# Recurrent stage of a two-layer latent backbone: three reorderings in one change

## The chip, the cores and the metric

One Trainium2 chip. The kernel runs on all 8 cores, each core has one of the 8 batch rows (2048 latent tokens of width 1024 and 256 context tokens) and shares nothing with the others. The metric is the device time in microseconds of the slowest core.

## The reference

Two layers over x (2048 x 1024 per core). The even layer has four differential attention heads beside four bidirectional HGRN2 heads, the odd layer a chunked spatial-gating branch beside a short gated convolution. What the change touches is the recurrent mixer of the even layer, the even layer's output projection, and the modulation rows that come from the conditioning:

```python
def step(S, inp):                      # one chunk of 64 tokens, per head, forward and flipped
    qb, kb, vb, gb = inp
    G = jnp.cumsum(gb, axis=2)
    ...
    o = einsum('bhts,bhsv->bhtv', A, vb) + einsum('bhtk,bhkv->bhtv', qb * exp(G), S)
    S_new = exp(G_last)[..., None] * S + einsum('bhsk,bhsv->bhkv', kb * exp(G_last - G), vb)
    return S_new, o
...
shift, scale, gate = adaln(c[:, None, :], ada_w, ada_b)   # silu(c) @ ada_w + ada_b, split in three
...
y = concatenate([attn_out(o_al) * silu(pl[3]), hgrn_out(o_bl) * silu(pl[8])], axis=-1)
x_new = x + gate * matmul(y, w_out)
```

## The kernel before

Each engine has one program, written out in order: first adaLN rows, then the input projection of the attention part, then attention (16 blocks of 512 queries, head by head), then the recurrent stage (`pe_hgrn`, `act_hgrn`, `dve_hgrn`, `pool_hgrn`), then the joint tail (`*_tail`: output projection of layer 0, residual, norm and first mixer of layer 1, tile by tile of 128 tokens) and at last the convolution branch with the output projection of layer 1 (`*_conv`). The engines synchronise by semaphores; each runs its own queue strictly in order, so an instruction that waits holds everything that stands behind it on that engine.

The recurrent stage handles 20 pairs, five for each of four heads: pair p of a head is one block of the forward scan and one block of the backward scan, 512 tokens each, 256 in pair 0 (the context). Step s runs from -2 to 21. The order of a step is a written list for each engine, `HGRN_STEP`; every name in it stands for one kind of work, on the pair that `step_events` assigns:

- f: the forget-gate projection of pair s+2 on TensorE (`f_ahead` and `f_last`, one direction each, 8 matmuls, L785), whose Exp on ScalarE (L879, the first work of a ScalarE step), Ln (L926), Exp (L931) and Ln (lf, L939, the last work of a ScalarE step) belong to pair s+1.
- scan (VectorE L1065, both directions), M (decays at chunk middles, ScalarE L949 and L953), sub (GpSimd L1100), E (four Exp on ScalarE, L890 and L894), kg (GpSimd L1108, keys times decay) and qg (VectorE L1043) of pair s.
- T (transposes of kg, TensorE L802, copied by ScalarE L916), A (TensorE L813, VectorE L1010), and the state updates U0 and U1 (TensorE L833, VectorE L1030, eight multiply-adds in a row of each direction, then GpSimd L1126) of pair s-1.
- O, X, Y, fin: output blocks in steps whose number is 1 or 2 modulo 5 (from 6 on) and in steps 20 and 21: O is TensorE L846 and L852 and a square on ScalarE (L978); X and Y are the sums of squares SS of the two outputs (TensorE L871, ScalarE L984 and L986); fin is VectorE L1070 and GpSimd L1114. In steps 0 and 4 modulo 5 and in step 1, X and Y are instead two q projections (TensorE L793, ScalarE L965).
- ada: a piece of the adaLN matrix for the later rows (TensorE L860, 16 matmuls with one column, ScalarE L969 copies two columns out, GpSimd L116 then loads the next piece); mods: the transposed result, which is stored and read back as broadcast rows, `gate_bc` among them.
- v: value projections (TensorE L765, VectorE L1001), one tile each, in steps -2 to 2.

PSUM has eight banks. f uses bank 0 or 1 by its direction, T, ada and mods bank 1, q and SS bank 0, A and the decays banks 2 and 3, U banks 4 and 5, O and v banks 6 and 7. `HgrnUses` walks TensorE's order and gives each use the counts of `full` and `free` to wait for.

At the end of the stage (step 18), GpSimd's queue issues `load_wo0` (the even output weights, cast on the way to bf16) and `load_wC`; the SP queue (`sp_joint`) issues the first two x tiles, broadcast rows and constants. In the tail, tile t's projection (L1232) is multiplied by the gate (L1329, twice), the x tile is added (L1333), ScalarE squares it (L1291), GpSimd forms the root (L1378, L1380), VectorE scales (L1351), GpSimd shifts (L1384), TensorE transposes (L1275); for tile t-2 follow the projections (L1258), Gelu (L1299, L1303), the norm (VectorE L1359, L1361, GpSimd L1391, VectorE L1365), and the spatial mix of tile t-3 (L1249). `sp_tail` issues the load of x tile t+2 (L1199) and the store of tile t (L1200).

Of the kernel before, what the change touches and what calls it, by code (L numbers as in the profile page):

```python
# [11 lines left out]
D = 1024  # L12
# [559 lines left out]
ADA_STEPS = tuple(range(2, 18))  # L572
# [18 lines left out]
def pair_groups(p):  # L591
# [4 lines left out]
V_STEP = (-2, -2, -2, -1, -1, -1, -1, 0, 0, 0, 0, 1, 1, 1, 1, 2, 2, 2)  # L596

HGRN_STEP = {
# [3 lines left out]
    "pool": ("sub", "U0", "kg", "load", "ada", "U1", "fin"),  # L602
# [24 lines left out]
def step_events(name, s):  # L627

    a = {"f": s + 1, "ln": s + 1, "exp": s + 1, "lf": s + 1, "f_ahead": s + 2, "f_last": s + 2,
         "T": s - 1, "A": s - 1, "U0": s - 1, "U1": s - 1}.get(name, s)  # L630
    if name in ("f", "ln", "exp", "lf", "scan", "M", "sub", "E", "kg", "qg", "T", "A"):
        if 0 <= a < N_PAIRS and (name not in ("qg", "A") or a % 5):
            yield name, a, 0
    elif name in ("f_ahead", "f_last"):
        if 0 <= a < N_PAIRS:
            yield "f", a, 1 if name == "f_ahead" else 0
    elif name == "load":
        yield name, s, 0
# [35 lines left out]
class HgrnUses:  # L674
# [222 lines left out]
def act_hgrn(k):  # L897
# [3 lines left out]
    for what, a, i in hgrn_order("act"):  # L901
# [15 lines left out]
        elif what == "f":  # L917
            if a == 0:
                w.wait_ge(s["oneB"], 1)
            for d in (1, 0):  # L920
                act_sigma_exp(k, of, a, d)
        elif what == "ln":
            for d in (1, 0):
                sg = k.sig[par][d][:, 0:nt]
                w.wait_ge(s["free%d" % of["f", a, d].bank], of["f", a, d].after)
                act.activation(out=sg, in_=sg, func=AF.Ln, bias=k.oneB[:, 0:1]).then_inc(s["sg_ln"], 1)  # L926
        elif what == "exp":
            for d in (1, 0):
                sg = k.sig[par][d][:, 0:nt]
                w.wait_ge(s["sg_ln"], 2 * a + 2 - d)  # L930
                act.activation(out=sg, in_=sg, func=AF.Exp, scale=-1.0).then_inc(s["sg"], 1)  # L931
        elif what == "lf":
# [4 lines left out]
            for d in range(2):  # L937
                w.wait_ge(s["sg"], 2 * a + 2 - d)
# [50 lines left out]
def dve_hgrn(k):  # L989
# [5 lines left out]
    for what, a, i in hgrn_order("dve"):  # L995
# [70 lines left out]
        elif what == "fin":  # L1066
# [3 lines left out]
            dve.scalar_tensor_tensor(out=o1, in0=k.bank(u.bank), scalar=k.hgT[:, 0:1], in1=k.ors[n % 2], op0=ALU.mult, op1=ALU.mult).then_inc(s["free%d" % u.bank], 1)  # L1070


def pool_hgrn(k):
# [3 lines left out]
    for what, a, i in hgrn_order("pool"):  # L1077
# [3 lines left out]
        if what == "load":  # L1081
# [5 lines left out]
            if a == N_PAIRS - 2:  # L1087
# [3 lines left out]
                u = of["ada", len(ADA_STEPS) - 1, 0]  # L1091
                w.wait_ge(s["full%d" % u.bank], u.full)
                load_wo0(k)
# [34 lines left out]


def load_wo0(k):  # L1130
    for lo, hi in ((0, 6), (6, 8)):
        k.pool.dma_start(out=k.o_wos[lo // 6], in_=k.ewout_d[lo * 128:hi * 128, :].rearrange("(c p) n -> p c n", p=128)).then_inc(k.s["wo0"], 16)
# [44 lines left out]
def sp_joint(k):  # L1177
    sp, w, s = k.sp, k.w["sp"], k.s
    w.wait_ge(s["sg"], 2 * N_PAIRS)
    for t in range(2):  # L1180
        sp.dma_start(out=k.o_xt[t], in_=k.x_d[t * 128:(t + 1) * 128, :]).then_inc(s["oxt%d" % t], 16)
    w.wait_ge(s["kg"], 2 * N_PAIRS)
# [4 lines left out]
    sp.dma_start(out=k.vgS, in_=k.vg_d.partition_broadcast(128)).then_inc(s["cconst"], 16)  # L1187
    w.wait_ge(s["fin"], 16)
    sp.dma_start(out=k.gate_bc[1], in_=k.mods_d[0, 3 * D:4 * D].partition_broadcast(128)).then_inc(s["gate_bc1"], 16)


def sp_tail(k):
# [3 lines left out]
    for t in range(N_TILES):  # L1196
        w.wait_ge(s["xnew"], t + 1)
# [23 lines left out]
def pe_tail(k):  # L1221
# [57 lines left out]
def act_tail(k):  # L1279
# [3 lines left out]
    for t in range(N_TILES + 3):  # L1283
# [6 lines left out]
        if t < N_TILES:  # L1290
            sq = act.activation(out=k.xm[t % 2], in_=k.xnew[t % 3], func=AF.Square, accum_out=k.t_stat[:, 0, t:t + 1])  # L1291
            w.at(sq, s["xnew"], t + 1)
# [24 lines left out]
def dve_tail(k):  # L1317
    dve, w, s = k.dve, k.w["dve"], k.s
    us = TailUses(k.bk["dve"])
    for t in range(N_TILES + 3):  # L1320
        if t < N_TILES:
            for n in range(2):
                u = us.o[t][n]
                w.wait_ge(s["gate_bc"], 16)
# [4 lines left out]
                dve.tensor_tensor(out=k.xnew[t % 3][:, n * 512:(n + 1) * 512], in0=k.bank(u.bank), in1=k.gate_bc[0][:, n * 512:(n + 1) * 512], op=ALU.mult).then_inc(s["free%d" % u.bank], 1)  # L1329
            w.wait_ge(s["oxt%d" % (t % 2)], 16 * (t // 2 + 1))  # L1330
            for u in us.o[t]:
                w.wait_ge(s["free%d" % u.bank], u.after)
            dve.tensor_tensor(out=k.xnew[t % 3], in0=k.xnew[t % 3], in1=k.o_xt[t % 2], op=ALU.add).then_inc(s["xnew"], 1)  # L1333
# [133 lines left out]
def dve_conv(k):  # L1467
# [3 lines left out]
    for n in range(17):  # L1471
# [66 lines left out]
def lay_out(k, nc):  # L1538
# [134 lines left out]
    AR.f32(2 * D)  # L1673
# [189 lines left out]
```

## Time and profile before

| | |
|---|---|
| median of 3 runs | 1223.04 us (1217.96 to 1281.01) |
| the profiled execution | 1221.21 us, its slowest core (core 4) spans 1220.2 us |
| spans of the cores | 1213.4 to 1220.2 us |
| granted TensorE clock, mean of a core | 0.938 to 0.946 |
| busy, share of the span | PE 82%, DVE 53%, ACT 54%, POOL 39% |

The span runs from the first to the last instruction of core 4; 1.0 us of the execution lie around it. A row of the timeline gives start, duration, engine, line, operation and in brackets the idle time before it with its releaser. PEclk is the granted clock as a share of 2.4 GHz; 0.5 is 1.2 GHz.

### The profile page before, as it was taken

Reading aid. Unit: us, or ns where it says so; the run is one execution under the profiler, and the core shown is the slowest. Engines: PE = TensorE matmul, PEld = TensorE weight load, DVE = VectorE, ACT = ScalarE, POOL = GpSimd, SP = SyncE. Lnnn points to the kernel's source line nnn. Section 1 sums busy time; section 2 is a strip of 40 time slices with the busy share of each in tenths; the row PEclk is TensorE's granted clock in tenths of the full one; section 3 lists DMA queues with packets and bytes.
Section 4 is the critical chain, followed back from the end, with each engine's and each line's share of the span. In section 5 each row is a group of like instructions: output and inputs, shape, how many; then the busy total and the mean of one; then the engine's idle time right before and its main releaser. Section 6 shows DMA issues by size and latency. Waiting matters only on the chain.

```text
span 1220.2 us, 21554 instructions; the slowest of 8 cores (1213.4 to 1220.2 us)
## 1 busy us (share of the span) xinstructions
PE 1001.7 (82%) x7381; PEld 527.7 (43%) x7453; DVE 640.7 (53%) x1387; ACT 659.8 (54%) x967; POOL 472.8 (39%) x477
## 2 busy tenths in 40 slices
PE   1579999999999999987665756636788887899998
PEld 0234554565555555433333333314344443344443
DVE  3349896234433444134656666583576675355343
ACT  1146666999999998444466575752334333322200
POOL 2269995111101111113556566573444443222100
PEclk9899999999999999998787997967799998999999
DMA  9971210700000000201422422139633234320167
GB/s 201 165 145 52 70 35 1 122 2 1 2 16 1 2 1 2 35 1 18 61 35 30 67 36 35 19 81 179 179 98 105 77 97 121 69 69 19 69 207 276
DMA packets 44701, 85.55 MB, mean 70 GB/s; under 512 B 4752, under 2 KB 29488, under 8 KB 43440
## 3 DMA queue, kind: packets, MB, share of 16 engines
q0 software_dynamic: 27600, 31.46, 17.7%
q1 hardware_dynamic: 16992, 52.69, 13.8%
q8 instruction: 61, 1.00, 0.3%
q14 instruction: 48, 0.39, 0.1%
HBM read 98.81 MB, written 16.79 MB: 95 GB/s over the span
## 4 chain that ended last, share of the span: by engine, by line
PE 64%; DVE 10%; issue 9%; ACT 7%; DMA 5%; POOL 3%; another core or an unknown queue 0%; DVEq 0%; ACTq 0%; POOLq 0%; SPq 0%
PE psum L464 13%; PE psum L1426 9%; PE psum L428 7%; PE psum L1435 5%; PE psum L785 4%; PE psum L1258 4%; DMA arena<-ada_w 3%; DVE arena L1065 3%; PE psum L765 3%; PE psum L775 2%; PE psum L272 2%; PE psum L275 2%; PE psum L1232 2%; PE psum L286 2%; DMA arena<-x 2%
## 5 line engine op out<-in xcount | busy, mean ns | idle before, releaser
L479 ACT ACTIVATE arena<-psum 128x1024 bf16<-128x1024 f32 x288 | 266.0, 1105 | 8.1 <-PE psum L464 8.0
L464 PE MATMUL psum<-arena 128*128 128x129 bf16 x2304 | 184.1, 222 | 8.3 <-DVE arena L499 6.1
L464 PEld LDWEIGHTS psum<-arena 128*128 128x128 bf16 x2304 | 131.7, 98 | 77.0 <-issue 62.0
L785 PE MATMUL psum<-arena 128*128 128x512 bf16 (+1 forms) x306 | 79.2, 410 | 50.4 <-ACT arena L969 41.0
L428 PE MATMUL psum<-arena 64*128 64x512 bf16 x576 | 112.5, 388 | 2.0 <-DVE arena L351 1.2
L1426 PE MATMUL psum<-arena 128*128 128x512 bf16 x502 | 111.8, 383 | 0.5
L1030 DVE SCALAR_TENSOR_TENSOR arena<-arena,psum 128x128 f32<-128x128 f32 x272 | 73.3, 340 | 73.2 <-PE psum L833 72.3
L552 POOL TENSOR_TENSOR arena<-arena 128x4 f32<-128x4 f32 x16 | 16.1, 1008 | 216.9 <-DVE arena L521 216.9
L1258 PE MATMUL psum<-arena 128*128 128x512 bf16 x382 | 88.9, 390 | 0.3 <-issue 0.2
L1126 POOL TENSOR_TENSOR arena<-arena 128x512 bf16<-128x512 f32 x64 | 69.0, 1098 | 50.9 <-DVE arena L1030 50.9
L1426 PEld LDWEIGHTS psum<-arena 128*128 128x128 bf16 x512 | 50.5, 99 | 61.4 <-issue 2.3
L1291 ACT ACTIVATE arena<-arena 128x1024 bf16<-128x1024 f32 x16 | 16.9, 1057 | 101.8 <-DVE arena L1333 101.8
L785 PEld LDWEIGHTS psum<-arena 128*128 128x128 bf16 x320 | 32.5, 109 | 86.1 <-issue 63.3
L1232 PE MATMUL psum<-arena 128*128 128x512 bf16 x241 | 58.7, 398 | 5.1 <-POOL arena L1114 4.4
L1100 POOL TENSOR_TENSOR arena<-arena 128x256 f32<-128x256 f32 (+3 forms) x40 | 22.5, 583 | 102.9 <-ACT arena L949 102.9
L1521 POOL TENSOR_TENSOR arena<-arena 128x512 bf16<-128x512 f32 x16 | 25.7, 1609 | 92.4 <-DVE arena L1493 92.4
L1065 DVE TENSOR_TENSOR_SCAN arena<-arena 128x512 f32<-128x512 f32 (+1 forms) x40 | 57.3, 1472 | 0.3
L1258 PEld LDWEIGHTS psum<-arena 128*128 128x128 bf16 x384 | 38.0, 100 | 44.5 <-issue 5.1
L377 POOL TENSOR_TENSOR arena<-arena 128x1024 bf16<-128x1024 f32 x18 | 42.3, 2353 | 38.0 <-DVE arena L327 37.8
L389 POOL TENSOR_TENSOR arena<-arena 128x16 f32<-128x16 f32 (+1 forms) x18 | 50.0, 2776 | 15.8 <-DVE arena L344 15.8
L1435 PE MATMUL psum<-arena 128*128 128x512 bf16 x251 | 55.2, 379 | 0.3
L499 DVE COPY arena<-psum 128x390 f32<-128x390 f32 (+1 forms) x48 | 21.9, 512 | 63.1 <-PE psum L464 63.1
(183 smaller groups left out, 1847.6 us busy)
## 6 DMA issues: line engine op xcount, KB each, us to landing
arena<-x SPq DMA_DIRECT2D x32, 512.0 KB, 4.3
out<-arena SPq DMA_DIRECT2D x32, 512.0 KB, 4.9
arena<-ada_w POOLq DMA_DIRECT2D x16, 512.0 KB, 5.7
arena<-out SPq DMA_DIRECT2D x16, 512.0 KB, 5.2
arena<-ada_w POOLq DMA_DIRECT2D x4, 1024.0 KB, 31.3
arena<-even_w_A POOLq DMA_DIRECT2D x4, 1024.0 KB, 58.2
arena<-odd_w_D POOLq DMA_DIRECT2D x4, 1024.0 KB, 12.4
arena<-odd_w_out SPq DMA_DIRECT2D x8, 512.0 KB, 3.7
```

The lines of the kernel that those rows point to most:

```text
L389: pool.tensor_tensor(out=k.qrs[t % 2][:, lo:16], in0=k.qss[t % 2][:, lo:16], in1=k.mh[:, lo:16], op=ALU.pow).then_inc(s["qrs"], 1)
L428: mm = pe.matmul(k.bank(3 + 2 * (g % 2) + m), lhsT=k.qkT[rows, 4 + b // 4, j * 128:(j + 1) * 128], rhs=k.qkT[rows, b // 4, q0:q0 + 512], s ...
L464: mm = pe.matmul(acc_of(k, m, t)[:, 0:129], lhsT=k.Et[g % 3][:, m * 512 + t * 128:m * 512 + (t + 1) * 128], rhs=k.vaug[:, j, b // 4, 0:129 ...
L479: e = act.activation(out=k.Et[g % 3], in_=k.psum[:, 3 + 2 * (g % 2):5 + 2 * (g % 2), :].rearrange("p b n -> p (b n)"), func=AF.Exp)
L785: mm = pe.matmul(k.bank(u.bank)[:, 0:nt], lhsT=k.wB[h % 2][:, 1 + i, c, :], rhs=k.hT[:, c, t0:t0 + nt], start=(c == 0), stop=(c == 7))
L1030: dve.scalar_tensor_tensor(out=k.Vin[d][:, cn % 8, :], in0=k.Vin[d][:, c % 8, :], scalar=m_of(k, a, d, c), in1=pu, op0=ALU.mult, op1=ALU.a ...
L1065: dve.tensor_tensor_scan(out=H, data0=k.smask[:, 0:nt], data1=H, initial=first, op0=ALU.mult, op1=ALU.add).then_inc(s["G"], 1)
L1126: pool.tensor_tensor(out=k.Smid[d][:, c0 - 4:c0, :], in0=k.Vin[d][:, c0 % 8:c0 % 8 + 4, :], in1=m_of(k, a, d, c0, 4).unsqueeze(2).to_broad ...
L1232: mm = pe.matmul(k.bank(u.bank), lhsT=k.yT[:, c, t * 128:(t + 1) * 128], rhs=k.o_wo[c][:, n * 512:(n + 1) * 512], start=(c == 0), stop=(c ...
L1258: mm = pe.matmul(k.bank(u.bank), lhsT=k.h1[:, c, i * 128:(i + 1) * 128], rhs=k.wC[:, g, c, :], start=(c == 0), stop=(c == 7))
L1426: mm = pe.matmul(k.bank(u.bank), lhsT=k.wD[j][:, g, c, :], rhs=k.h1[:, c, b * 512:(b + 1) * 512], start=(c == 0), stop=(c == 7))
L1435: mm = pe.matmul(k.bank(u.bank), lhsT=k.yT[:, c, i * 128:(i + 1) * 128], rhs=k.o_wo[c][:, n * 512:(n + 1) * 512], start=(c == 0), stop=(c ...
```

## The change

It does several things in the recurrent stage and at the seam to the tail.

1. The order of the step lists is changed: on TensorE, O comes first and both f projections come behind U1 ("both gate products of a step behind the second updates"); ada stands ahead of X. On ScalarE, O and X move forward (O ahead of T, X behind M). On VectorE qg comes ahead of U1. On GpSimd kg comes ahead of U0. Direction 0 of f comes first instead of direction 1.
2. ada and mods use banks 6 and 7 (the output banks) in place of bank 1; two ada pieces are done in each of eight steps, and none in an output step. The two q projections of a step, and the two SS, use different banks (0 and 1).
3. The gate of layer 0's residual goes into the weights: eight chunks of `even_w_out` are loaded in f32 by the SP queue into three staging buffers (`o_stg`), and VectorE multiplies each by `gate_bc[0]` into bf16 (`wo`, three in step 19, three in step 20, two in step 21). The tail then adds x directly to the projection in PSUM (L1329 alone, L1333 is gone), and its first tile waits for each chunk. `load_wo0` is gone, the first x tiles are issued after the last kg and have their own place.
4. The value projections are shifted a little among steps -2 to 2.

```diff
-ADA_STEPS = tuple(range(2, 18))
+ADA_STEPS = (3, 3, 4, 4, 5, 5, 8, 8, 9, 9, 10, 10, 13, 13, 14, 14)
...
-V_STEP = (-2, -2, -2, -1, -1, -1, -1, 0, 0, 0, 0, 1, 1, 1, 1, 2, 2, 2)
+V_STEP = (-2, -2, -1, -1, -1, 0, 0, 0, 0, 0, 1, 1, 1, 1, 1, 2, 2, 2)
...
-    "pe": ("T", "A", "O", "U0", "X", "ada", "mods", "f_ahead", "Y", "U1", "f_last", "v"),
-    "act": ("f", "ln", "T", "M", "exp", "O", "E", "ada", "mods", "X", "Y", "lf"),
-    "dve": ("mods", "scan", "A", "U0", "U1", "qg", "fin", "v"),
-    "pool": ("sub", "U0", "kg", "load", "ada", "U1", "fin"),
+    "pe": ("O", "T", "A", "ada", "mods", "X", "U0", "Y", "U1", "f_ahead", "f_last", "v"),
+    "act": ("f", "ln", "O", "T", "M", "X", "exp", "E", "ada", "mods", "Y", "lf"),
+    "dve": ("mods", "scan", "A", "U0", "qg", "U1", "fin", "v", "wo"),
+    "pool": ("sub", "kg", "U0", "load", "ada", "U1", "fin"),
...
+    elif name == "wo":
+        for c in range(8):
+            if s == N_PAIRS - 1 + c // 3:
+                yield "wo", c, 0
...
-        elif what in ("T", "ada", "mods"):
+        elif what == "T":
             self.of[what, a, i] = bk.take(1)
-        elif what in ("q", "SS"):
-            self.of[what, a, i] = bk.take(0)
+        elif what in ("ada", "mods"):
+            self.of[what, a, i] = bk.take(6 + a % 2)
+        elif what == "q":
+            self.of[what, a, i] = bk.take(0 if i in (1, 2) else 1)
+        elif what == "SS":
+            self.of[what, a, i] = bk.take(self.of["n", a, i] % 2)
...
+        elif what == "wo":
+            w.wait_ge(s["gate_bc"], 16)
+            w.wait_ge(s["wos%d" % (a % 3)], 16 * (a // 3 + 1))
+            dve.tensor_tensor(out=k.o_wo[a], in0=k.o_stg[a % 3], in1=k.gate_bc[0], op=ALU.mult).then_inc(s["wo0"], 1)
...
     w.wait_ge(s["sg"], 2 * N_PAIRS)
+    for c in range(3):
+        sp.dma_start(out=k.o_stg[c], in_=k.ewout_d[c * 128:(c + 1) * 128, :]).then_inc(s["wos%d" % c], 16)
+    w.wait_ge(s["kg"], 2 * N_PAIRS)
     for t in range(2):
         sp.dma_start(out=k.o_xt[t], in_=k.x_d[t * 128:(t + 1) * 128, :]).then_inc(s["oxt%d" % t], 16)
-    w.wait_ge(s["kg"], 2 * N_PAIRS)
...
+    for c in range(3, 8):
+        w.wait_ge(s["wo0"], c - 2)
+        sp.dma_start(out=k.o_stg[c % 3], in_=k.ewout_d[c * 128:(c + 1) * 128, :]).then_inc(s["wos%d" % (c % 3)], 16)
...
-    w.wait_ge(s["wo0"], 32)
...
+                    w.at(mm, s["wo0"], c + 1)
...
-                dve.tensor_tensor(out=k.xnew[t % 3][:, n * 512:(n + 1) * 512], in0=k.bank(u.bank), in1=k.gate_bc[0][:, n * 512:(n + 1) * 512], op=ALU.mult).then_inc(s["free%d" % u.bank], 1)
...
-            dve.tensor_tensor(out=k.xnew[t % 3], in0=k.xnew[t % 3], in1=k.o_xt[t % 2], op=ALU.add).then_inc(s["xnew"], 1)
+                dve.tensor_tensor(out=k.xnew[t % 3][:, n * 512:(n + 1) * 512], in0=k.bank(u.bank), in1=k.o_xt[t % 2][:, n * 512:(n + 1) * 512], op=ALU.add).then_inc(s["free%d" % u.bank], 1)
```

## Rows read from the trace of the kernel before

**Rows 1.** Busy time by stage: stretch, length, engines' busy us, PEclk, DMA share, GB/s.

```profile
686.00:757.20 71.20, 45.64 (x433) 25.89 (x436) 46.00 (x101) 47.59 (x94) 45.02 (x46) 0.88 0.30 38
...
846.80:1019.50 172.70, 145.68 (x783) 70.24 (x797) 114.61 (x181) 58.41 (x97) 73.62 (x72) 0.95 0.39 108
```

**Rows 2.** ScalarE's waits in 686 to 757 us: us in total, times, longest.

```profile
ACT arena L965 <- PE psum L793: 8.4, 2, 5.1
ACT arena L949 <- DVE arena L1065: 6.5, 3, 3.1
ACT arena L984 <- PE psum L871: 3.4, 2, 1.7
ACT arena L879 <- POOL arena L1108: 1.8, 1, 1.8
ACT arena L879 <- PE psum L785: 1.7, 3, 0.8
```

**Rows 3.** ScalarE's waits in 510 to 812 us, the two largest of Rows 2.

```profile
ACT arena L965 <- PE psum L793: 30.7, 8, 5.1
...
ACT arena L984 <- PE psum L871: 14.0, 6, 4.2
```

**Rows 4.** Timeline of step 14.

```profile
734.23 2.04 POOL L1126 TENSOR_TENSOR arena<-arena 128x512 bf16<-128x512 f32 x2 [0.99 <-DVE arena L1030]
...
736.23 2.50 POOL L1108 TENSOR_TENSOR arena<-arena 128x512 bf16<-128x512 f32 x2
...
738.87 0.38 ACT L879 ACTIVATE arena<-psum 128x256 f32<-128x256 f32 x1 [1.84 <-POOL arena L1108]
...
741.72 2.57 DVE L1065 TENSOR_TENSOR_SCAN arena<-arena 128x512 f32<-128x512 f32 x2
...
748.08 2.93 PE L785 MATMUL psum<-arena 128*128 128x512 bf16 x8 [2.94 <-ACT arena L969]
...
750.80 2.58 PE L793 MATMUL psum<-arena 128*128 128x512 bf16 x8
...
753.47 0.58 ACT L965 COPY arena<-psum 128x512 f32<-128x512 f32 x1 [5.07 <-PE psum L793]
...
753.99 2.15 DVE L1030 SCALAR_TENSOR_TENSOR arena<-arena,psum 128x128 f32<-128x128 f32 x8 [6.45 <-PE psum L833]
754.20 1.89 PE L785 MATMUL psum<-arena 128*128 128x512 bf16 x7 [0.49 <-ACT arena L965]
754.95 0.58 ACT L879 ACTIVATE arena<-psum 128x512 f32<-128x512 f32 x1
```

**Rows 5.** Timeline of step 11, TensorE's output block.

```profile
699.93 0.63 PE L852 MATMUL psum<-arena 128*128 128x64 bf16 x16 [1.68 <-POOL arena L1126]
```

**Rows 6.** Timeline of one tile in the tail.

```profile
917.31 0.43 SPq L1200 DMA_DIRECT2D out<-arena  x1
...
925.50 1.28 DVE L1329 TENSOR_TENSOR arena<-psum,arena 128x512 f32<-128x512 f32 x2
925.73 0.38 PE L1249 MATMUL psum<-arena 128*128 128x128 bf16 x4 [1.56 <-DVE arena L1365]
...
926.89 1.23 DVE L1333 TENSOR_TENSOR arena<-arena 128x1024 f32<-128x1024 f32 x1
...
928.55 0.43 SPq L1200 DMA_DIRECT2D out<-arena  x1
```

**Rows 7.** DMA of 840 to 844 us, by queue: packets, MB, share.

```profile
q0 software_dynamic: 30, 0.74, 108.9%
q1 hardware_dynamic: 30, 0.00, 1.1%
```

**Rows 8.** DMA issues at 824.7 and 854.5 us: KB, us to landing; then TensorE's first tail matmuls.

```profile
arena<-v_gain SPq DMA_DIRECT2D x1, 256.0 KB, 40.0
...
arena<-x SPq DMA_DIRECT2D x1, 512.0 KB, 14.8
...
846.78 9.02 PE L1232 MATMUL psum<-arena 128*128 128x512 bf16 x31 [4.39 <-POOL arena L1114]
```

More of the change, by code:

```diff
@@ L635, in step_events @@
         if 0 <= a < N_PAIRS:
-            yield "f", a, 1 if name == "f_ahead" else 0
+            yield "f", a, 0 if name == "f_ahead" else 1
     elif name == "load":
@@ L919, in act_hgrn @@
                 w.wait_ge(s["oneB"], 1)
-            for d in (1, 0):
+            for d in range(2):
                 act_sigma_exp(k, of, a, d)
         elif what == "ln":
-            for d in (1, 0):
+            for d in range(2):
                 sg = k.sig[par][d][:, 0:nt]
@@ L927, in act_hgrn @@
         elif what == "exp":
-            for d in (1, 0):
+            for d in range(2):
                 sg = k.sig[par][d][:, 0:nt]
-                w.wait_ge(s["sg_ln"], 2 * a + 2 - d)
+                w.wait_ge(s["sg_ln"], 2 * a + d + 1)
                 act.activation(out=sg, in_=sg, func=AF.Exp, scale=-1.0).then_inc(s["sg"], 1)
@@ L937, in act_hgrn @@
             for d in range(2):
-                w.wait_ge(s["sg"], 2 * a + 2 - d)
+                w.wait_ge(s["sg"], 2 * a + d + 1)
                 act.activation(out=k.Hb[par][:, d, 1:1 + nt], in_=k.sig[par][d][:, 0:nt], func=AF.Ln, scale=k.lbv[:, 2, d, h:h + 1], bias=k.oneB[:, 0:1]).then_inc(s["lf"], 1)
@@ L1090, in pool_hgrn @@
                     w.wait_ge(s["full%d" % u.bank], u.full)
-                u = of["ada", len(ADA_STEPS) - 1, 0]
-                w.wait_ge(s["full%d" % u.bank], u.full)
-                load_wo0(k)
                 load_wC(k)
@@ L1126, in pool_hgrn @@
                 pool.tensor_tensor(out=k.Smid[d][:, c0 - 4:c0, :], in0=k.Vin[d][:, c0 % 8:c0 % 8 + 4, :], in1=m_of(k, a, d, c0, 4).unsqueeze(2).to_broadcast([128, 4, 128]), op=ALU.mult).then_inc(s["Smid%d" % d], 1)
-def load_wo0(k):
-    for lo, hi in ((0, 6), (6, 8)):
-        k.pool.dma_start(out=k.o_wos[lo // 6], in_=k.ewout_d[lo * 128:hi * 128, :].rearrange("(c p) n -> p c n", p=128)).then_inc(k.s["wo0"], 16)
 def load_wC(k):
@@ L1187, in sp_joint @@
     sp.dma_start(out=k.vgS, in_=k.vg_d.partition_broadcast(128)).then_inc(s["cconst"], 16)
+    for c in range(3, 8):
+        w.wait_ge(s["wo0"], c - 2)
+        sp.dma_start(out=k.o_stg[c % 3], in_=k.ewout_d[c * 128:(c + 1) * 128, :]).then_inc(s["wos%d" % (c % 3)], 16)
     w.wait_ge(s["fin"], 16)
-    sp.dma_start(out=k.gate_bc[1], in_=k.mods_d[0, 3 * D:4 * D].partition_broadcast(128)).then_inc(s["gate_bc1"], 16)
+    sp.dma_start(out=k.gate_bc[1], in_=k.mods_d[0, 3 * D:4 * D].partition_broadcast(128)).then_inc(s["gate_bc"], 16)
 def sp_tail(k):
@@ L1196, in sp_tail @@
     for t in range(N_TILES):
-        w.wait_ge(s["xnew"], t + 1)
+        for u in us.o[t]:
+            w.wait_ge(s["free%d" % u.bank], u.after)
         if t + 2 < N_TILES:
@@ L1201, in sp_tail @@
     for c in range(8):
-        if c >= 3:
+        if c < 3:
+            w.wait_ge(s["wo0"], 8)
+        else:
             w.wait_ge(s["wo1"], c - 2)
@@ L1290, in act_tail @@
         if t < N_TILES:
+            w.wait_ge(s["free%d" % us.o[t][0].bank], us.o[t][0].after)
             sq = act.activation(out=k.xm[t % 2], in_=k.xnew[t % 3], func=AF.Square, accum_out=k.t_stat[:, 0, t:t + 1])
-            w.at(sq, s["xnew"], t + 1)
+            w.at(sq, s["free%d" % us.o[t][1].bank], us.o[t][1].after)
             sq.then_inc(s["t_sum"], 1)
@@ L1323, in dve_tail @@
                 u = us.o[t][n]
-                w.wait_ge(s["gate_bc"], 16)
+                w.wait_ge(s["oxt%d" % (t % 2)], 16 * (t // 2 + 1))
                 if t >= 3:
@@ L1495, in dve_conv @@
             c = n - 2
-            w.wait_ge(s["gate_bc1"], 16)
-            w.wait_ge(s["wos%d" % (c % 3)], 16 * (c // 3 + 1))
+            w.wait_ge(s["gate_bc"], 32)
+            w.wait_ge(s["wos%d" % (c % 3)], 16 * (len(range(c % 3, 8, 3)) + c // 3 + 1))
             dve.scalar_tensor_tensor(out=k.o_wo[c], in0=k.o_stg[c % 3], scalar=0.5 if c < 4 else 1.0, in1=k.gate_bc[1], op0=ALU.mult, op1=ALU.mult).then_inc(s["wo1"], 1)
@@ L1637, in lay_out @@
     k.wC = AR.bf16(3, 8, 512)
-    STG = AR.top
     k.o_stg = [AR.f32(D) for _ in range(3)]
     assert AR.top <= 4 * NT
-    AR.top = STG
-    k.o_xt = [AR.f32(D) for _ in range(2)]
     AR.top = 0
@@ L1650, in lay_out @@
     assert AR.top <= WB
+    k.o_wo = []
     AR.top = WB
-    k.o_wos = [AR.bf16(6, D)]
+    k.o_wo += [AR.bf16(D) for _ in range(6)]
     AR.top = W2
-    k.o_wos.append(AR.bf16(2, D))
-    k.o_wo = [k.o_wos[c // 6][:, c % 6, :] for c in range(8)]
+    k.o_wo += [AR.bf16(D) for _ in range(2)]
     AR.top = MISC
@@ L1672, in lay_out @@
     AR.top = SG
-    AR.f32(2 * D)
+    k.o_xt = [AR.f32(D) for _ in range(2)]
     k.bc1 = AR.f32(2 * D)
```

3 lines of the change are left out of this document (removed).

## Prediction

> **What bounds the kernel now.** I began with the busy times by stage [rows 1]. The change touches two of them. For the recurrent stage I take one head, steps 10 to 14 (686 to 757 us, 71.2 us): no engine is full, TensorE and ScalarE are busy 45.6 and 47.6 us [rows 1]. So a chain that runs through several in-order queues sets the time, and the next view is who waits. ScalarE's five largest waits in this head are 21.8 us together [rows 2]. ScalarE has the most work there and every step passes through its list from f to lf, so what ends its waits sets the pace. The largest wait is for the second q projection (8.4 us in two), then the scan (6.5), the second sum of squares (3.4), kg (1.8) and f (1.7). The same two waits on Y come to 30.7 and 14.0 us over the whole stage [rows 3].
>
> Step 14 shows where the largest comes from [rows 4]. TensorE stands 2.94 us at f_ahead until ScalarE has emptied ada's bank, because both use bank 1; ScalarE copies it only behind its four Exp. f_ahead then runs at a lower clock (8 matmuls in 2.93 us, where the next f has 7 in 1.89), Y stands behind it, and ScalarE waits 5.07 us for Y. At the start of the step ScalarE had waited 1.84 us for kg, which had stood behind U0's 2.04 us on GpSimd. The step lasts from 738.87 to 754.95, 16.1 us.
>
> The tail (847 to 1019 us) looks like TensorE, 146 of 173 us [rows 1]. One tile shows otherwise [rows 6]: tiles follow each other by 11.24 us (928.55 less 917.31), and in each TensorE stands 1.56 us until VectorE has the normalised values. The loop is VectorE L1329 (1.28), L1333 (1.23), ScalarE's square, the root on GpSimd, L1351, L1384 and L1391 on GpSimd, L1365, and L1329 again, with no slack: L1333 begins 1.39 us after L1329 began.
>
> **The change part by part.**
>
> *Banks and the order of ada, X and Y.* With ada in bank 6 or 7 and Y in the other bank than X, neither has to wait for ScalarE, and Y no longer stands behind f_ahead. The waits for Y and for kg go: 8.4 + 3.4 + 1.8 = 13.6 us a head [rows 2]. kg now stands ahead of U0, so its 1.84 us is what goes at the start of step 14 [rows 4]. U0 in turn comes up to 2.5 us later on GpSimd, kg's length; the last multiply-adds of U1 wait for that, and behind them fin and the next scan. I put that at 1.1 us a head, since the scan is waited for anyway [rows 2]; if the whole 2.5 us came through in each of four steps it would be 10.
>
> *f behind U1.* TensorE's f now waits for U1, which waits for VectorE's U0, and so for the scan. U0 is eight multiply-adds, 2.15 us, and it stands behind A and the scan, 2.57 us in step 14 [rows 4]. By my working through the lists f_ahead starts some 7 us after a ScalarE step begins and f_last ends 10.5 to 13 us after, against ScalarE's steps of 10 to 15 us. In the two output steps there is room. In the other three f_last is 1 to 2 us late. Today's waits for f are 1.7 us a head [rows 2]; I add 2.5. If both f run as the slow one of step 14 (2.93 us, nearly 6 for both [rows 4]), 2 to 3 us more in each of these three steps.
>
> *O first.* In the steps 1 modulo 5 the output block needs the last decayed states of the pair before, from GpSimd. TensorE waited 1.68 us for them in step 11 [rows 5], with transposes already issued. Now T stands behind O, and on ScalarE the square stands ahead of T and M. ScalarE would stand 3 us there instead of 1.2 for the scan: I add 1.7, between nothing and 4. In the other output step everything that O needs is old. Sum of what comes back: 1.1 + 2.5 + 1.7 = 5.3; bounds 0 and 20.
>
> A head thus takes 71.2 - 13.6 + 5.3 = 62.9 us, 8.3 less. Heads 1 and 2 are whole; of head 3 three of five steps count, of head 0 about the same, since its first steps are held by the value projections whose work remains. That makes 3.3 heads, 27 us. A check from the other side: the two waits for Y over the stage are 44.7 us [rows 3], 3.8 times those of this head (11.8), so 3.3 is careful.
>
> *Two ada pieces in a step.* The pieces stay 16. They leave the fullest steps, and the loads (0.9 us of GpSimd each) go two at a time behind kg. ScalarE's copies are 0.16 us each. Nothing, cover being ScalarE's Exps; half a microsecond a step if not.
>
> *Qg ahead of U1, direction 0 first, values shifted.* These rearrange work within steps whose sum stays. Nothing, plus or minus 3 us.
>
> *Weights times gate.* Eight multiplications of 128 x 1024 on VectorE. The nearest row is L1333, f32, the same size: 1.23 us [rows 6], so 10 us of VectorE in steps 19 to 21, where VectorE has idle time but a strict order. The first three stand ahead of A and U0 of step 20; TensorE's O of that step comes first, so I put them at 1 us. The next three stand ahead of the last fin. They hold the end back only if their chunks are late. Chunks 3 to 5 are issued by the SP queue behind x tiles, broadcast rows and constants, while the 3 MB load for the odd layer runs in the other queue. In 840 to 844 us the two queues passed 30 packets each, 0.74 MB against practically none [rows 7]: one large packet of 24 KB (0.74 MB by 30) goes for each small one of the SP queue. A 256 KB row that was issued in that time took 40 us to land, an x tile somewhat later 14.8 [rows 8]. The change softens this: `load_wo0` no longer stands ahead of the 3 MB load, which therefore ends earlier, by my reckoning at about 832 us of the old clock instead of 860, and chunks 0 to 2 come before it. Then some 2.3 MB of x, rows and constants must pass before chunk 3. I expect chunks 3 to 5 at about 844 to 847; VectorE holds the last two fin for 5 us, TensorE's first tail matmul (846.78 [rows 8]) is late by as much. Bounds: 0 (landed in time) and 25 (as late as the 40 us row). Chunks 6 and 7 add nothing that I can name beyond 1.5 us.
>
> The Trainium skill, "DMA: Bandwidth & Descriptors", section on queues, rings and completion order, says that each DMA engine changes between its queues packet by packet. The trace agrees with its 30 and 30 packets. It speaks against putting weights in 4 KB rows beside a transfer in large packets, and it is the second rival below.
>
> *The tail without L1333.* The add of x takes the place of the multiplication, in the same shape, so L1329 keeps its 1.28 us, and the square starts 1.3 us earlier in each tile. 11.24 - 1.29 = 9.95 us. What is late next is TensorE itself: 11.24 less its wait of 1.56 is 9.68 [rows 6], so the VectorE loop stays just ahead and all of it counts. Twelve tiles in steady state give 12 x 1.29 = 15.5; the first tiles give 1.3 each and the landing of the third x tile, 14.8 us [rows 8], shortens since less traffic is left beside it. I count 4.5 for the beginning: 20 us in all, bounds 13 and 24.
>
> **Sum.** 1221.2 (the profiled execution) - 27 (stage) + 1 + 5 (seam) - 20 (tail) = 1180. The median of the three runs is 1.8 us higher, but the lowest is 3 lower; I stay at 1180.
>
> **Rivals.**
>
> 1. *The recurrent stage gives back what it gains* (0.14). f behind U1 at the lower clock, O blocking T, and the late U0 add up to about the 13.6 us of a head. For it: TensorE would idle 3 to 5 us ahead of U1 in steps without outputs, and after 2.94 us of idle the f of step 14 was slow [rows 4]. Against it: the two heads of output work keep it busy. Time 1221 + 5 - 20 = 1206.
>
> 2. *The chunks come late* (0.14). The 3 MB load starves the SP queue and the last fin is held 20 us instead of 5. For it: [rows 7, 8]. Against: the load ends earlier. Time 1195.
>
> 3. *Slower than before: the loop closes over TensorE* (0.05). T of the next step now stands behind both f. U1, two f, T and A, (O or q and ada), ScalarE's copy for T, U0 on TensorE, U0 on VectorE, and U1 again is a loop of one step. With f at about 1.7 us each it takes 8.5 to 12.5 us and ScalarE's list is longer. With TensorE at half its clock all along it takes 14 to 21 us, some 85 a head against 71.2, which costs 46 us over 3.3 heads: 1221 + 46 + 5 - 20 = 1252. It decides as soon as the granted clock of the stage, now 0.88 [rows 1], falls below about 0.65, where this loop passes 71 us a head.
>
> 4. *The tail does not follow* (0.05). The square starts earlier but something else on VectorE or GpSimd holds L1391 and L1365, so that only 5 of 20 us come. Time 1195.
>
> **How the numbers follow.** The forecast, 1180 with its own range 1164 to 1194, has 0.62. Range: rivals 2 and 4 lie at 1195, rival 1 at 1206, so 1162 to 1206 leaves out rival 3, the far ends and half of rival 1. Changes within 2% (1199 to 1247) are about what a measurement of this kernel can tell from none. Faster by over 2%: the forecast, rival 4, nearly all of rival 2, 0.80; within: rival 1 and parts of the others, 0.17; slower: 0.03.
>
> **What would show it.** Right: no wait of TensorE's f on ScalarE's ada copy; ScalarE's waits on Y near zero, its waits on f up to 3 or 4 us a head and a wait for O in steps 6, 11, 16; a head of about 63 us; the stores of the tail 9.9 to 10.0 us apart with TensorE's wait for L1365 at 0.3; VectorE idle ahead of the fourth multiplication with a DMA as its releaser. Wrong: a granted clock in the stage well under 0.88, heads of 70 us, or no idle time ahead of wo.

## The result, and the profile after

The changed kernel takes 1224.26 us (median of 15 runs, 1220.42 at the least) against 1220.15 us of the kernel before on the same chips. The ratio is 1.004, 95% interval 1.0025 to 1.0054. The forecast was 1180, with a range from 1162 to 1206: the change brings nothing where 41 us were expected. Some executions ran slower, with the cores of one die at a lower granted clock; the ratios, and the medians in the table of experiments, leave these out. The profiled execution took 1224.26 us, its span on the slowest core is 1223.0 us.

First I cut the span at two points that both kernels have: the start of the last scan of the recurrent stage, and TensorE's first matmul of the tail. Before, these are at 812.16 and 846.78 us ([rows 8] has the second). After, from the timeline:

```profile
829.37 4.46 DVE L1073 TENSOR_TENSOR_SCAN arena<-arena 128x512 f32<-128x512 f32 x2
...
869.72 9.40 PE L1243 MATMUL psum<-arena 128*128 128x512 bf16 x32 [7.99 <-POOL arena L1123]
```

The parts are then 812.2 → 829.4 up to the last scan (17.2 us later), 34.6 → 40.4 for the seam (5.7 more), and 373.4 → 353.3 from the first tail matmul to the end (20.1 less). Seam and tail are what the sum had: +6 and -20. The first part was to come 27 us earlier and came 17 us later, a miss of 44 us. The whole error lies in the recurrent stage.

The stage's waits name it. First TensorE's, then ScalarE's, from 510 to 870 us (us in total, times, longest):

```profile
PE psum L868 <- DMA arena<-ada_w: 43.3, 10, 10.8
PE psum L841 <- DVE arena L1038: 40.4, 17, 6.9
PE psum L860 <- POOL arena L1135: 13.5, 5, 4.8
```

```profile
ACT arena L973 <- PE psum L801: 56.6, 6, 14.5
ACT arena L957 <- DVE arena L1073: 26.7, 11, 5.4
ACT arena L986 <- PE psum L860: 25.9, 11, 7.3
ACT arena L887 <- PE psum L793: 25.6, 27, 2.2
```

The first line has no counterpart before: there, no matmul of ada waited for its weights in this stage. L973 is the q copy, which was L965; its 30.7 us of [rows 3] have become 56.6. So the wait on q that the change was to remove has not gone; it has another cause.

The timeline of steps 8 and 9 shows which, with the pieces' two loads on GpSimd and their use on TensorE:

```profile
671.68 1.04 POOL L1135 TENSOR_TENSOR arena<-arena 128x512 bf16<-128x512 f32 x1
...
672.66 0.62 POOL L741 DMA_DIRECT2D arena<-even_w_B  x1
...
673.27 1.77 POOL L116 DMA_DIRECT2D arena<-ada_w  x2
...
674.30 0.61 PE L821 MATMUL psum<-arena 128*128 128x128 bf16 x8
...
684.56 0.57 PE L868 MATMUL psum<-arena 128*128 128x1 bf16 x16 [9.66 <-DMA arena<-ada_w]
...
687.29 0.56 PE L868 MATMUL psum<-arena 128*128 128x1 bf16 x16 [2.16 <-DMA arena<-ada_w]
...
687.71 3.57 PE L801 MATMUL psum<-arena 128*128 128x512 bf16 x8
...
691.44 0.59 ACT L973 COPY arena<-psum 128x512 f32<-128x512 f32 x1 [13.52 <-PE psum L801]
```

GpSimd issues the two pieces at 673.27, behind kg, U0 and a weight load of 0.75 MB. TensorE asks for the first at 674.9, when A (L821) is done, 1.6 us after the issue. It stands 9.66 us until that piece is there, 11.3 us after the issue, and another 2.2 us for the second. TensorE's list is in order: q (L801) stands behind ada, runs its eight matmuls in 3.57 us after that idle time (an f of the same shape had seven in 1.89 us [rows 4]), and ScalarE stands 13.52 us for its first result. The ten waits are two in each step with pieces that follows another such step (4, 5, 9, 10 and 14). In steps 3, 8 and 13, whose pieces were fetched steps ahead, there is no wait. From issue to request the pairs have 1.6 to 2.8 us. The weight load stands ahead of the pair only in steps 3 and 8; the waits that follow, in steps 4 and 9, are 24.7 of the 43.3 us. The other 18.7 us are waited without it. The DMA digits of 660 to 700 us, one for each us, show engines without work until 675 and nearly full to 686:

```profile
DMA  0000000000000008999989999920000000000004
...
arena<-ada_w POOLq DMA_DIRECT2D x4, 512.0 KB, 9.3
arena<-even_w_B POOLq DMA_DIRECT2D x1, 768.0 KB, 9.0
```

The last column is us from issue to landing. Over the whole kernel the pieces' median rises from 5.7 us before to 7.9.

The forecast also said that a granted clock well below 0.88 would speak against it. A stretch of the stage and five steps of it, 8 to 12, show 0.79 and 0.78 (columns as in [rows 1]; busy us of PE, PEld, DVE, ACT and POOL, then the clock):

```profile
595.10:802.20 207.10, 132.76 (x1124) 70.48 (x1125) 117.08 (x251) 119.49 (x235) 114.93 (x111) 0.79 0.29 41
...
662.35:748.27 85.92, 52.48 (x468) 28.67 (x468) 48.56 (x101) 48.91 (x96) 48.52 (x48) 0.78 0.34 47
```

The same steps took 71.4 us before, and steps 10 to 14, the head of the forecast, take 81.3 where they took 71.2. ScalarE is busy 48.9 us in these 86, against 47.6 us in the 71 of [rows 1]: the work is nearly the same and idle time was added. The lower clock goes with TensorE's standing: over 510 to 770 us it is 0.80, against 0.87 before, and in e1, e2 and e11 below, where the waits are gone or short, 0.91, 0.91 and 0.87.

The tail is as worked out. One store, the next, and what lies between:

```profile
921.36 0.43 SPq L1210 DMA_DIRECT2D out<-arena  x1
...
929.57 1.28 DVE L1342 TENSOR_TENSOR arena<-psum,arena 128x512 f32<-128x512 f32 x2
929.79 0.38 PE L1261 MATMUL psum<-arena 128*128 128x128 bf16 x4 [0.24 <-DVE arena L1374]
...
931.29 1.27 SPq L1210 DMA_DIRECT2D out<-arena  x1
```

9.93 us from tile to tile against 11.24, and TensorE's wait is 0.24 us where it was 1.56 [rows 6].

### The profile page after: what moved, and what is told of

The parts are those of the page before. It is cut to its first block, busy times and chain, and to the rows that moved or that the text cites. A ratio compares the mean times of both kernels' runs of the same rounds, so it can differ in the third digit from the quotient of the medians.

```text
span 1223.0 us, 21657 instructions; the slowest of 8 cores (1208.2 to 1223.0 us)
## 1 busy us (share of the span) xinstructions
PE 1013.4 (83%) x7453; PEld 531.2 (43%) x7453; DVE 640.4 (52%) x1379; ACT 662.9 (54%) x967; POOL 480.0 (39%) x475
## 4 chain that ended last, share of the span: by engine, by line
PE 64%; DMA 10%; DVE 9%; issue 6%; ACT 5%; POOL 5%; another core or an unknown queue 0%; DVEq 0%; ACTq 0%; POOLq 0%; SPq 0%
PE psum L464 13%; PE psum L1435 9%; DMA arena<-ada_w 7%; PE psum L428 7%; PE psum L1270 6%; PE psum L1444 5%; PE psum L793 3%; PE psum L773 3%; PE psum L783 2%; PE psum L272 2%; PE psum L275 2%; PE psum L286 2%; PE psum L280 2%; DVE arena L1374 2%; PE psum L801 2%
## 5 line engine op out<-in xcount | busy, mean ns | idle before, releaser
L1117 POOL TENSOR_TENSOR arena<-arena 128x512 bf16<-128x512 f32 (+1 forms) x40 | 45.7, 1163 | 81.2 <-ACT arena L898 81.2
L1135 POOL TENSOR_TENSOR arena<-arena 128x512 bf16<-128x512 f32 x64 | 73.8, 1178 | 8.6 <-DVE arena L1038 8.6
L1073 DVE TENSOR_TENSOR_SCAN arena<-arena 128x512 f32<-128x512 f32 (+1 forms) x40 | 63.1, 1618 | 0.3
L1530 POOL TENSOR_TENSOR arena<-arena 128x512 bf16<-128x512 f32 x16 | 26.0, 1628 | 92.8 <-DVE arena L1502 92.8
L377 POOL TENSOR_TENSOR arena<-arena 128x1024 bf16<-128x1024 f32 x18 | 42.3, 2352 | 37.9 <-DVE arena L327 37.8
```

What stands on the lines that cost most here:

```text
L1073: dve.tensor_tensor_scan(out=H, data0=k.smask[:, 0:nt], data1=H, initial=first, op0=ALU.mult, op1=ALU.add).then_inc(s["G"], 1)
L1135: pool.tensor_tensor(out=k.Smid[d][:, c0 - 4:c0, :], in0=k.Vin[d][:, c0 % 8:c0 % 8 + 4, :], in1=m_of(k, a, d, c0, 4).unsqueeze(2).to_broad ...
```

## The experiments

All are compared with the kernel before on their own chip. "Scan" is the start of the last scan, "seam" the time from there to the first tail matmul, "rest" from there to the end of the span, all in us of the slowest core of the profiled execution. The cores of one execution differ by up to 15 us in their spans (1208.2 to 1223.0 for the changed kernel), so a few us between two rows of these three columns are not told from nothing. Ratios are of the timed runs, with 95% intervals.

| kernel | scan | seam | rest | median of timed runs | ratio |
|---|---|---|---|---|---|
| before | 812.2 | 34.6 | 373.4 | 1220.02 | 1 |
| after | 829.4 | 40.4 | 353.3 | 1223.62 | 1.004 [1.0025, 1.0054] |
| e1 no piece loads | 775.1 | 43.0 | 354.0 | 1171.0 | 0.957 [0.954, 0.960] |
| e2 single pieces | 779.2 | 45.5 | 354.3 | 1177.78 | 0.963 [0.960, 0.966] |
| e3 gate alone | 813.0 | 49.8 | 349.2 | 1214.74 | 0.993 [0.990, 0.995] |
| e4 recurrent part alone | 831.2 | 35.4 | 374.4 | 1240.86 | 1.014 [1.011, 1.017] |
| e5 f_ahead ahead of Y | 772.4 | 46.0 | 352.1 | 1174.58 | 0.961 [0.958, 0.964] |
| e6 O behind A | 780.8 | 43.8 | 354.4 | 1181.27 | 0.967 [0.964, 0.969] |
| e7 seam | 776.0 | 35.9 | 376.9 | 1191.18 | 0.975 [0.972, 0.977] |
| e8 one bank | 795.4 | 46.9 | 351.6 | 1195.49 | 0.979 [0.976, 0.981] |
| e9 small packets, chunk order | 775.6 | 37.8 | 365.4 | see below | none |
| e10 e9 and f_ahead | 775.4 | 38.6 | 364.1 | 1176.67 | 0.961 [0.957, 0.966] |
| e11 paired loads first | 788.3 | 41.0 | 351.4 | 1181.83 | 0.966 [0.961, 0.971] |
| e12 small packets alone | 774.1 | 48.7 | 350.9 | 1175.82 | 0.960 [0.956, 0.965] |

**e1: the loads left out.** The third piece and those after it are never fetched, and the wait for them is met by the first ones.

```
-            w.wait_ge(s["wa2%d" % (a % 2)], 16 * (a // 2 + 1))
+            w.wait_ge(s["wa2%d" % (a % 2)], 16)
...
-            load_later(k, a + 2)
+            pass
```

> The changed kernel with the adaLN pieces 2 to 15 not loaded (the matmuls run on the first two pieces, so the later modulation rows are wrong), everything else as changed. Theory A (TensorE waits for the pieces' DMA at the head of a step): its 43.3 us of waits for ada_w go, with them some 5 to 10 us of low clock behind them: 1170 to 1180 us, a head of 64 to 67 us instead of 86. Theory B (the new order itself is slow, f behind U1 and O first, and the DMA wait only covers another wait): less than half of that comes back, 1200 to 1215 us, the head above 72 us.

Measured 1171.0, 53 us below the changed kernel (by the ratios 57, since the kernel before is 3 us slower on this chip): the last scan is 54 us earlier, so the stage gives all of it. The later modulation rows are wrong in this run. ScalarE's wait for q is nearly gone:

```profile
ACT arena L957 <- DVE arena L1073: 28.5, 11, 5.4
ACT arena L986 <- PE psum L860: 22.5, 12, 7.3
ACT arena L887 <- PE psum L793: 21.6, 23, 2.2
ACT arena L924 <- PE psum L810: 20.0, 8, 7.4
ACT arena L973 <- PE psum L801: 4.1, 4, 1.6
```

Order and banks are those of the changed kernel. The loads with the waiting for them cost about 53 us. TensorE's waits are 43 of them; the rest is not taken apart, but the granted clock over 660 to 745 us is 0.90 here, and GpSimd has no pieces to issue. What of it is the waiting alone, e2 and e11 bound.

**e2: one piece a step**, in bank 1, behind U0 on TensorE and behind X on ScalarE, with all else of the change.

```
-ADA_STEPS = (3, 3, 4, 4, 5, 5, 8, 8, 9, 9, 10, 10, 13, 13, 14, 14)
+ADA_STEPS = tuple(range(2, 18))
...
-    "pe": ("O", "T", "A", "ada", "mods", "X", "U0", "Y", "U1", "f_ahead", "f_last", "v"),
+    "pe": ("O", "T", "A", "X", "U0", "ada", "mods", "Y", "U1", "f_ahead", "f_last", "v"),
-    "act": ("f", "ln", "O", "T", "M", "X", "exp", "E", "ada", "mods", "Y", "lf"),
+    "act": ("f", "ln", "O", "T", "M", "X", "ada", "mods", "exp", "E", "Y", "lf"),
...
-            self.of[what, a, i] = bk.take(6 + a % 2)
+            self.of[what, a, i] = bk.take(1)
```

> The changed kernel with one piece in each of steps 2 to 17 again, so that each load has two steps, in bank 1, with the piece behind U0 on TensorE and behind X on ScalarE, so that nobody waits for that bank. All of the computation. Theory A: no wait for ada_w; TensorE gets 0.5 us and ScalarE 0.15 us more in the output steps: 1172 to 1184 us. Theory B: above 1200 us.

1177.78, with every piece fetched, and no wait for a piece in the stage. A piece issued at 635.91 us is used at 654.03, 18 us later:

```profile
635.91 0.95 POOL L116 DMA_DIRECT2D arena<-ada_w  x1
...
654.03 0.55 PE L868 MATMUL psum<-arena 128*128 128x1 bf16 x16
```

So the fetching itself costs little; what cost was its distance from the use, though e2 also changes bank and place of ada (e11 below does not). The clock of the stage is back too, at 0.85 over 595 to 802 us and 0.90 over 660 to 745, where the changed kernel has 0.79 and 0.78:

```profile
595.00:802.00 207.00, 136.49 (x1331) 78.16 (x1329) 162.82 (x316) 146.81 (x280) 137.23 (x140) 0.85 0.42 65
660.00:745.00 85.00, 61.76 (x586) 35.12 (x584) 67.23 (x128) 60.87 (x118) 55.91 (x59) 0.90 0.38 48
```

The seam is 5 us longer than the changed kernel's: VectorE waits 14.7 us for chunks of the weights in all, against 7.0. The pieces now end in step 17 instead of 14.

**e3 and e4: each half alone.** e3 takes back the recurrent orders, banks and pairing and keeps weights times gate; e4 does the reverse. The core of the two edits:

```
-ADA_STEPS = (3, 3, 4, 4, 5, 5, 8, 8, 9, 9, 10, 10, 13, 13, 14, 14)
+ADA_STEPS = tuple(range(2, 18))
...
-    "pe": ("O", "T", "A", "ada", "mods", "X", "U0", "Y", "U1", "f_ahead", "f_last", "v"),
+    "pe": ("T", "A", "O", "U0", "X", "ada", "mods", "f_ahead", "Y", "U1", "f_last", "v"),
```

```
-    "dve": ("mods", "scan", "A", "U0", "qg", "U1", "fin", "v", "wo"),
+    "dve": ("mods", "scan", "A", "U0", "qg", "U1", "fin", "v"),
...
+                load_wo0(k)
```

> The kernel before with the gate multiplied into the weights and the shorter tail, its recurrent order, banks and pieces kept. If the tail gives 20 us and the seam takes 5: 1205 us (1200 to 1210). If the chunks hold the last outputs for 20 us: 1220. Per tile 9.95 us.

> The kernel before with the new orders, banks and paired pieces alone, its tail kept. Theory A: the DMA waits of 43 us and the clock behind them outweigh a gain of about 27: 1235 to 1245 us, the head 86 us. Theory B gives the same total, but would keep it in the first run of this set.

e3 took 1214.74, between its two forecasts, and e4 1240.86: -0.7% and +1.4%, which add to +0.6%, near the +0.4% measured together. In e4 the wait is there to the tenth:

```profile
PE psum L864 <- DMA arena<-ada_w: 43.3, 10, 10.4
```

The parts of the table show that e4 loses its 19 us ahead of the last scan, with seam and rest as before. e3 wins 24 us behind the first tail matmul and pays 15 in the seam, where VectorE waits 13.5 us for the chunks. As in e2, the last pieces are made in step 17, and the trace shows what that does. The SP queue stores and reads back the gate row first (L416, L418, to 811.47 us) and issues the first three chunks right behind it at 811.56, 1 us ahead of the 3 MB load (812.52). In the changed kernel the chunks go at 823.75, 5 us ahead of that load (828.88). The row itself is not late: VectorE's first product starts at 825.02 without a wait, and the second is the one that waits 11.1 us for its chunk. In e2 the chunks are 4.3 us ahead of the load (774.38, 778.65), and the third is waited for 7.5 us. How many us this order costs, no run separates.

**e5: f_ahead ahead of Y** (on e2), for what f behind U1 costs.

```
-    "pe": ("O", "T", "A", "X", "U0", "ada", "mods", "Y", "U1", "f_ahead", "f_last", "v"),
+    "pe": ("O", "T", "A", "X", "U0", "ada", "mods", "f_ahead", "Y", "U1", "f_last", "v"),
```

> As the second run (single pieces, bank 1, 1179 us) but the first f projection of a step stands ahead of Y and U1 again on TensorE. If f behind U1 costs what the prediction gave it (2.5 us a head, 3.3 heads) and the clock stays up with TensorE busy ahead of U1: 1168 to 1173 us, ScalarE's waits for f 21.2 us falling under 12. If ScalarE is bound elsewhere: 1177 to 1181.

ScalarE's waits for f fall from 21.2 to 7.3 us, those for q rise from 2.2 to 14.7. The scan is 6.8 us earlier, the median 3.2 lower, but the intervals of the ratios overlap (0.958 to 0.964 and 0.960 to 0.966). f behind U1 costs some 3 us, and that is not told from nothing.

**e6: O behind T and A** (on e2).

```
+    "pe": ("T", "A", "O", "X", "U0", "ada", "mods", "Y", "U1", "f_ahead", "f_last", "v"),
+    "act": ("f", "ln", "T", "M", "O", "X", "ada", "mods", "exp", "E", "Y", "lf"),
```

> As the second run but O stands behind T and A on TensorE, and behind T and M on ScalarE. If O first costs the 1.7 us a head of the prediction: 1172 to 1176 us, ScalarE's waits for O 15.3 us falling under 10. If the early square pays for it (X earlier on both engines): 1180 to 1186.

1181.27, 3.5 us above e2, intervals overlapping. O first costs nothing that shows. Over 510 to 870 us ScalarE's wait for O (L986) does fall, from 27.3 us in e2 to 13.8, but the wait for the second sum of squares rises from 0.8 to 6.8, and no time is won.

**e8: q and SS in one bank** (on e2).

```
-            self.of[what, a, i] = bk.take(0 if i in (1, 2) else 1)
+            self.of[what, a, i] = bk.take(0)
...
-            self.of[what, a, i] = bk.take(self.of["n", a, i] % 2)
+            self.of[what, a, i] = bk.take(0)
```

> As the second run but both q projections and both sums of squares in bank 0, as before the change. If the two banks carry the gain (waits for Y were 11.8 us a head before): back by 20 us or more, 1200 us. If the order carries it, since X is now read early by ScalarE and f no longer stands ahead of Y: 1179 to 1185 us.

1195.49, 17.7 us above e2, and the intervals are apart: between the two forecasts, nearer to the one for the banks. X and Y in two banks are worth that much, about half of the 33 us by which e2's last scan is earlier than before. ScalarE's waits for f show it: 46.0 us in 38 times, where e2 has 21.2 in 23.

```profile
ACT arena L887 <- PE psum L793: 46.0, 38, 2.4
```

**e11: the pair of loads first on GpSimd** (on the changed kernel). One line, which leaves the pairing as it is:

```
-    "pool": ("sub", "kg", "U0", "load", "ada", "U1", "fin"),
+    "pool": ("sub", "ada", "kg", "U0", "load", "U1", "fin"),
```

> The changed kernel, pairs and banks 6 and 7 kept, with the loads of the next two pieces issued ahead of kg on GpSimd instead of behind kg, U0 and the weight load. They go out some 8 to 10 us earlier. If TensorE's wait is the distance from issue to use: its 43.3 us of waits for ada_w fall to 5 to 12, 1224 goes to 1185 to 1195 us (kg comes 1.8 us later). If the wait is DMA bandwidth: less than 15 us come back, 1210 or more.

1181.83: 42 us come back, against the 44 by which the stage missed its forecast. TensorE's wait falls from 43.3 to 11.7 us, five times instead of ten, and at most 3.3:

```profile
PE psum L868 <- DMA arena<-ada_w: 11.7, 5, 3.3
```

The number and size of the transfers are those of the changed kernel, and two still go together. Only their place in GpSimd's list is different. That does two things which this run does not part: the pair is issued earlier in every step, and in steps 3 and 8 the 768 KB load of weights goes behind it and no longer ahead.

**e7, e9, e10, e12: the seam.** e7 (on e2) has the pieces in steps 0 to 15, the 3 MB load behind the last step and chunks 3 to 5 ahead of x and the rows.

```
-ADA_STEPS = tuple(range(2, 18))
+ADA_STEPS = tuple(range(0, 16))
...
-            if a == N_PAIRS - 2:
...
+            if a == N_PAIRS:
...
+    for c in range(3, 6):
+        w.wait_ge(s["wo0"], c - 2)
+        sp.dma_start(out=k.o_stg[c % 3], in_=k.ewout_d[c * 128:(c + 1) * 128, :]).then_inc(s["wos%d" % (c % 3)], 16)
...
-    for c in range(3, 8):
+    for c in range(6, 8):
```

> As the second run with another seam: pieces in steps 0 to 15, so the gate row is there in time; the 3 MB load issued in step 20, not 18; chunks 3 to 5 issued ahead of x tiles, rows and constants. All of the computation. If the seam's excess (scan of pair 19 to the first tail matmul takes 45 us there and 34.6 in the kernel before) is the late gate row and the chunks behind the 24 KB packets: 1168 to 1173 us, VectorE's waits for chunks 14.7 us falling under 4. If the tail then waits for the 3 MB load instead: 1175 to 1182 with a wait of TensorE for its DMA at the third tile.

A miss: 1191.18, above e2. The seam shrinks to 35.9 us as expected, but the last two chunks are not there when TensorE has done six matmuls:

```profile
811.97 2.72 PE L1243 MATMUL psum<-arena 128*128 128x512 bf16 x6 [3.90 <-POOL arena L1120]
...
835.06 2.45 DVE L1082 TENSOR_TENSOR arena<-arena 128x1024 bf16<-128x1024 f32 x2 [24.63 <-DMA arena<-even_w_out]
836.34 0.61 PE L1243 MATMUL psum<-arena 128*128 128x512 bf16 x1 [21.65 <-DVE arena L1082]
```

Chunks 6 and 7, in 4 KB rows of the SP queue and behind its x tiles and broadcast rows, stand beside the 3 MB load in GpSimd's queue and a 1 MB load behind that. First 811 to 835 us, then 812 to 824 of it (packets, MB, share of the engines' time):

```profile
q0 software_dynamic: 240, 3.01, 71.2%
q1 hardware_dynamic: 745, 1.75, 22.8%
...
q0 software_dynamic: 83, 1.97, 95.4%
q1 hardware_dynamic: 83, 0.11, 3.7%
```

e9 cuts that load into six of 0.5 MB, two in each of the steps 18 to 20, and e12 does this alone, on e2:

```
+            if a >= N_PAIRS - 2:
...
+                load_wC_part(k, a - (N_PAIRS - 2))
```

> As the seam run (1191 us, where chunks 6 and 7 landed 24.6 us late behind the 3 MB load) but the 3 MB load is cut into six loads of 0.5 MB, two in each of steps 18, 19 and 20, so that its packets have 4 KB instead of 24. Pieces in steps 0 to 15 and chunks 3 to 5 ahead of the rows as there. If the packet size is what starves the SP queue: 1168 to 1173 us, waits for chunks under 5 us, first tail matmul about 36 us after the scan of pair 19. If the DMA is simply full: chunk waits stay at 10 to 20 us, 1180 to 1190.

> The single-piece run (1179 us) with the 3 MB load cut into six as above, nothing else changed: gate row and chunk order as there. If packet size is the larger part of its 14.7 us of waits for chunks: 1170 to 1174 us. If the late gate row and the order are: 1177 to 1180.

The longest wait for a chunk in e9 is 11.3 us instead of 24.6. It took 1179.7 and 1179.9 us, two times only and so without a ratio, against 1168 to 1173 expected. Its rest, 365.4 us, is still 11 above e2's. In e12 VectorE waits 12.3 us for chunks, 6.7 at the longest, where e2 has 14.7 and 7.5, and the ratio (0.956 to 0.965) is not told apart from e2's: smaller packets alone did not remove the waits. e10 is e9 with f_ahead ahead of Y:

```
+    "pe": ("O", "T", "A", "X", "U0", "ada", "mods", "f_ahead", "Y", "U1", "f_last", "v"),
```

> The run before with the first f projection ahead of Y as well, the combination of what helped: 4 us less than that run, 1164 to 1169 us, if the two gains (stage and seam) add. If the end of the stage hides one of them: the same as that run.

1176.67, a ratio of 0.961 [0.957, 0.966]: no better than e5 or e12. The three are 4% faster than the kernel before and than the changed one, and cannot be told apart. What holds the seam is not taken apart: e7 moved pieces, 3 MB load and chunks at once, gained 10 us there and lost more behind it.

## Why the prediction was wrong

**The failed step** is "Two ada pieces in a step", put at "Nothing, cover being ScalarE's Exps; half a microsecond a step if not". It counted GpSimd's issues and ScalarE's copies of the pieces and not their landing. The cover named is no cover: TensorE is what waits, not ScalarE. The step should have asked of each piece where it is issued (at the end of step s on GpSimd, once TensorE has used the piece two back), where it is used (step s+1, right behind A), and how long it takes (5.7 us at the median before, for one). With single pieces, two buffers mean two steps of lead, 18 us in e2. With pairs in consecutive steps the same two buffers leave less than one, and here 1.6 to 2.8 us. Measured: 43.3 us of wait in ten times. The time is 53 us less without the loads (e1) and 42 less with the same loads issued earlier (e11).

The change list also moved ada from behind U0 to a place ahead of X. That took the rest of the lead and put q, and with it ScalarE, behind the wait. e11 shows that the place of the issue alone is enough to repair it: the order on TensorE stays and 42 us come back.

**The other terms.** *Banks and order*: the two banks for X and Y are worth 17.7 us (e8). *f behind U1*: put at 2.5 us a head, 8 us in all; e5 has some 3, at the edge of what is measured. *O first*: put at 1.7 a head, 5.6 in all; e6 finds none. The late U0, put at 1.1 a head, no run tried. *The stage as a whole*, without the waits: -27 forecast; the last scan is 33 us earlier in e2 and 37 in e1. The terms of what comes back look too large, which is the smaller error and has the other sign. *Seam*: +6 forecast, +5.7 measured. That the three first products cost 1 and the chunks 5 was not taken apart; VectorE waited 6.3 us at the longest for a chunk:

```profile
861.70 3.72 DVE L1082 TENSOR_TENSOR arena<-arena 128x1024 bf16<-128x1024 f32 x3 [6.25 <-DMA arena<-even_w_out]
```

*Tail*: -20 forecast, -20.1 measured, by 9.93 us a tile against 9.95.

That e2 took 1178 and the forecast was 1180 is partly chance: its stage is 6 us better than forecast and its seam 5 us worse.

**The rivals.** Rival 1, that the stage gives back what it gains, had the right place with the wrong mechanism: f, O and the late U0 are as they were in e11, and 42 us came back. Rival 2, the late chunks, did not happen in the changed kernel beyond 7.0 us of waits, but the improved ones have 8 to 25 us of them (8.2 in e11, 14.7 in e2, 24.6 in e7). Rival 3 named a low clock; the clock did fall to 0.79, but while TensorE stood for the DMA, and it came back when the waits went (e1, e2), so the loop over TensorE was not it. None of the rivals had a piece that lands late, though the trace of before had the pieces' landing times and the diff had the steps.

## What to carry to other kernels

When a change regroups or moves work whose operands are fetched as it goes, count for each fetch the time from its issue to its first use on the engine's in-order list, and hold it against the landing time in the DMA issues of the trace; the buffers that gave two steps of lead to single pieces give less than one to pairs. A wait at the head of an in-order list holds all that stands behind it: here 43 us of waits, and 42 to 53 us of time. If such a wait appears, move the issue ahead in its own queue before undoing the change (e11: one line, 42 us).

## What the runs showed of the hardware

- Two queues that both have work shared the engines by the packet and not by the byte. From 812 to 824 us of e7 each passed 83 packets, 1.97 MB in the one (24 KB to a packet) and 0.11 MB in the other. The Trainium skill, "DMA: Bandwidth & Descriptors", section on queues, rings and completion order, says that an engine takes its queues in turn by the packet, and these counts agree with it. What the size of the packets costs in time is not shown. In e9 the load in six pieces, issued from 775 to 802 us instead of whole at 798.8, left 11.3 us as the longest wait for a chunk where e7 had 24.6. In e12, where only this load was cut and spread, the waits stayed near e2's.
- A pair of 512 KB loads with conversion, behind one of 768 KB, kept the DMA engines nearly full for 11 us in the changed kernel (675 to 686). The first of the pair was there 11.3 and 12.4 us after its issue in the two steps with such a load, and 5.9 to 7.2 us in the three without; the median before was 5.7.
- The two scans of a step (128x512 each) took between 2.45 and 4.01 us in the kernel before, 3.91 in the last step, and 4.46 in the last step of the one after, where a product of GpSimd (829.51, 2.04 us) ran beside them; one ran beside the 3.91 us too (813.91, 3.00 us). Whether that is the cause was not tried.
